# Sixteen gate products inside an attention: pieces in groups of four at every second block, in place of groups of two at each

**Profile.** The page is one execution under the profiler, slowest core; times in us unless marked ns, Lnnn a source line. Parts: engine busy times, 40 slices in busy tenths (PEclk is TensorE's granted clock), DMA queues, the critical chain, the costliest instruction groups (busy, mean ns, idle before and its releaser), DMA issues.

```text
span 1820.0 us, 22915 instructions
## 1 busy us (share of the span) xinstructions
PE 1602.4 (88%) x7904; PEld 1202.8 (66%) x7904; DVE 977.7 (54%) x2217; ACT 748.6 (41%) x1376; POOL 495.1 (27%) x209
## 2 busy tenths in 40 slices
PE   7999898889599999996499999999968799978877
PEld 6876565568378888884377777777737568744445
DVE  7146553282787767677744455444552374156633
ACT  6227665423432323233434445444452332246642
POOL 4542222233145445443021111112102223400002
PEclk9999999999699999998699999999988889979998
DMA  6831111262244555553011111101101122200001
GB/s 195 176 120 36 65 58 53 92 231 93 74 148 160 174 171 173 163 173 116 18 52 35 35 35 46 35 35 42 33 18 35 58 71 70 81 24 1 1 12 58
DMA packets 47345, 148.59 MB, mean 82 GB/s; under 512 B 5766, under 2 KB 8070, under 8 KB 47144
## 3 DMA queue, kind: packets, MB, share of 16 engines
q1 hardware_dynamic: 36328, 112.45, 19.8%
q10 hardware_dynamic: 10944, 35.20, 6.0%
HBM read 141.01 MB, written 6.62 MB: 81 GB/s over the span
## 4 chain that ended last, share of the span: by engine, by line
PE 56%; DVE 11%; issue 4%; ACT 3%; DVEq 1%; ACTq 0%
PE ps L311 29%; PE ps L315 14%; PE ps L1067 3%; PE ps L1103 2%; PE ps L482 2%; PE ps L512 2%; PE ps L501 2%; DVE b_sb L600 1%; DVE xn L1685 1%; DVE sqsum L359 1%; DVE x2l L1677 1%; DVE ropea L1704 1%; PE ps L1079 1%; DVE b_sb L637 1%; PE ps L363 0%
## 5 line engine op out<-in xcount | busy, mean ns | idle before, releaser
L871 POOL TENSOR_TENSOR w_l<-raw,w_h 128x1024 fp32r<-128x1024 f32 (+1 forms) x189 | 475.0, 2514 | 1137.1 <-ACT w_h L296 1137.1
L296 ACT ACTIVATE w_h<-raw 128x1024 fp32r<-128x1024 f32 x189 | 199.7, 1058 | 500.4 <-PE ps L311 448.2
L311 PE MATMUL ps<-x2h,w_h 128*128 128x512 f32 x832 | 248.8, 368 | 47.0 <-DVE x2l L1677 21.5
L311 PE MATMUL ps<-x1h,w_h 128*128 128x512 f32 x584 | 241.5, 414 | 30.8 <-POOL w_l L871 19.4
L311 PE MATMUL ps<-x2h,w_l 128*128 128x512 f32 x832 | 234.6, 351 | 0.0
L315 PE MATMUL ps<-x2l,w_h 128*128 128x512 f32 x832 | 233.9, 350 | 0.0
L311 PE MATMUL ps<-x1h,w_l 128*128 128x512 f32 x584 | 233.5, 400 | 0.0
L315 PE MATMUL ps<-x1l,w_h 128*128 128x512 f32 x584 | 232.9, 399 | 0.0
L311 PEld LDWEIGHTS ps<-x2h,w_h 128*128 128x128 f32 x832 | 134.6, 191 | 93.9 <-issue 48.2
L1637 DVE CUSTOM_DVE_ANT_0 terms<-mraw,crow 128x1024 f32<-128x1024 f32 x96 | 179.3, 1868 | 2.7 <-issue 0.3
L311 PEld LDWEIGHTS ps<-x1h,w_h 128*128 128x128 f32 x584 | 113.2, 194 | 59.2 <-issue 20.1
(11 more groups left out here) (256 smaller groups left out, 2371.3 us busy)
## 6 DMA issues: line engine op xcount, KB each, us to landing
raw<-in_w_mlp SPq DMA_DIRECT2D x64, 512.0 KB, 3.5
mraw<-in_w_mod ACTq DMA_DIRECT2D x51, 512.0 KB, 4.0
raw<-in_w_a SPq DMA_DIRECT2D x32, 512.0 KB, 3.4
raw<-in_w_att SPq DMA_DIRECT2D x25, 512.0 KB, 11.1
raw<-in_w_b SPq DMA_DIRECT2D x20, 512.0 KB, 3.4
raw<-in_w_g SPq DMA_DIRECT2D x16, 512.0 KB, 3.5
gates<-g_stage ACTq DMA_DIRECT2D x16, 256.0 KB, 2.0
raw<-in_w_up SPq DMA_DIRECT2D x8, 512.0 KB, 4.5
```

The costliest lines, as they stand in the source:

```text
L296: nc.scalar.activation(split(u)[0], raw[:, u % RAW], ACT.Copy).then_inc(w_hi, 1)
L311: mm = nc.tensor.matmul(o, w[:, k], xh(k), start=(first and k == k0 and wi == 0), stop=(last and k == k1 - 1 and wi == 1))
L871: nc.gpsimd.tensor_tensor(l[:, ks], raw[:, u % RAW, ks], h[:, ks].bitcast(F32), ALU.subtract).then_inc(w_lo, 1)
```

**Starting point.**

| | before |
|---|---|
| median of three runs | 1821.35 us (1820.37 to 1825.03) |
| profiled execution, its own time | 1821.82 us |
| its span | 1820.0 us |
| PE busy | 1602.4 us (88%) |
| DVE, ACT, POOL busy | 977.7, 748.6, 495.1 us |
| 130 to 345 us: PE, DVE, ACT, POOL busy | 191.34, 109.95, 134.82, 56.65 us |
| ACT split of a weight unit (L296), x189 | 1058 ns each |
| ACT copy of a gate unit (L769), x15 in 130 to 345 us | 598 ns each, 11.9 us idle before them, released by PE |

**Reference program.**

```python
(q_n, kc_n, vc_n, ks_n, vs_n, kw_n, vw_n, g_n,
 q_s, k_s, v_s, gate_a, gate_b) = jnp.split(u @ w_in[l], IN_OFFSETS, axis=-1)
...
o_a = nsa_attention(...)        # 4 query tiles of 128, 8 heads: selected, window, compressed
o_b = swa_sink_attention(...)   # 4 query tiles of 128, 8 heads, a band of 128 and a sink
y = jax.nn.sigmoid(gate_a) * (o_a @ w_up_nsa[l]) + jax.nn.sigmoid(gate_b) * (o_b @ w_up_swa[l])
```

**Modification.** PE makes four gate pieces at each even block and none at an odd one. ACT's reading of the finished unit moves from the fourth block of four to the third, and the tanh and store from the second to the first. Every unit has the same pieces, matmuls and copies as before.

```diff
         def gate_tiles(pe, x):
 
-            for y in (2 * x, 2 * x + 1):
+            for y in range(2 * x, 2 * x + 4) if x % 2 == 0 else ():
                 j, k = divmod(y, KT)
...
             j, k = divmod(x, 4)
-            if k == 3:
+            if k == 2:
                 unit_done(act, U_G + j)
...
-            if k == 1 and j:
+            if k == 0 and j:
                 j -= 1
...
             attn_act(act, A1)
-            for x in range(A1.blk[-1], 4 * N_G + 2):
+            for x in range(A1.blk[-1], 4 * N_G + 1):
                 gate_out(act, x)
```

**Predicted.** PE was taken to bound the attention stage; 21 us of added waits less 5.6 us saved gave 15 net, less some 6 us falling into existing DVE waits: +9 us, 1830 us, range 1820 to 1841.

**Effect.** Slower: a run takes 1.0% more time than it did.

The changed kernel takes 1838.7 us (median of 5 runs, 1833.13 to 1842.97) against 1821.35 us; the ratio, estimated from the single executions, is 1.0101 with a 95% interval of 1.0082 to 1.0120. The profiled execution took 1842.85 us, so it is one of the longer ones; its span is 1841.1 us, 21.1 us longer than before.

What follows compares the result with a forecast made beforehand.

Steps and rivals of the forecast that it cites:

- What bounds the stage: Attention stage: PE bounds it, busy 191 of 215 us, idle only 20.7 us before the transposes; gate pieces hide ACT's copy.
- The inner block: Inner blocks run without a wait in 2.56 us; bare, about 0.3 us of copy uncovered in some 24 odd blocks, 7 us.
- The blocks that open a step: Only the seven odd blocks forming a step of their own were priced higher, 0.9 us each, 6 us; others 0.3 us.
- The unit copy and split ahead of a bare block: ACT's 16 unit copies and splits, now just before a bare block's copy, hold it up by 0.5 us each, 8 us.
- I take some 6 us off: Discount in the attention stage: part of the new waits falls into the 17.8 us PE waited for DVE anyway.
- The 21 us of new waits: Attention stage, total added: 7 us in odd blocks, 6 us in single-block steps, 8 us from unit copies and splits.
- the saved group changes: PE's changes between attention and gate work: 31 groups fewer at 0.18 us each give back 5.6 us.
- The way named to the other side: Rival: new waits nearly all fall into PE's 17.8 us for DVE, saved changes remain, 1816 us; no chance of its own.

**Why the prediction had the direction right and half of the size.**

The forecast was 1830 us, 9 us more than before, with a range of 1820 to 1841. Measured were 1838.7 us: inside the range, and a loss of twice the size. The main cause of the loss of 17.4 us is that blocks without gate pieces leave PE nothing to do while ACT copies the transposed block. PE's waits for that copy rose from 4.0 to 19.2 us in the attention stage, and in the profiled executions nearly the whole loss lies in that stage, which grew from 224.9 to 245.6 us. The lower clock that followed the holes added up to some 6 us, an estimate from the granted clock in the traces.

Runs show the cause. Three pieces in even blocks and one in each odd block brought the waits for the copy down to 1.4 us. That kernel took 1828.72 us, still slower than the 1819.53 us of the kernel before beside it, because PE's waits for DVE's weights rose from 17.8 to 24.1 us where DVE met POOL. With POOL's work in the stage cut to four columns in all three orders, so that it could not disturb DVE, three and one took 1806.84 us against 1807.44 us for the order before the change, while four and none took 1831.98 us. The earlier reading of the unit by ACT, which the change also brought, is not what it takes: with it put back and four and none kept, the kernel took 1838.52 us.

- **What bounds the stage: right.** The prediction named PE, and read that the gate pieces hide ACT's copy. PE's idle time grew by 11.9 us with the same 1137 instructions.
- **The inner block: right.** It expected 0.3 us of uncovered copy in a bare inner block and 0.18 us saved for each group fewer. A block with four pieces took 3.93 us and a bare one 1.29 to 1.34 us, 5.2 to 5.3 us for the pair, against 5.12 us before.
- **The blocks that open a step: missed.** The prediction priced all bare blocks of longer steps at 0.3 us. The first block of such a step has no product behind its transposes; bare, it gave back only 0.54 us (1.88 to 1.34 us) of the 1.4 us of gate work taken out, a price of 0.9 us. Six of them are bare, so the term was some 3.5 us too small. With the groups moved to the odd blocks twelve were, the waits for the copy rose to 24.1 us, and the kernel took 1854.74 us. Those twelve are only part of it: the granted clock of that stage was 0.90.
- **The unit copy and split ahead of a bare block: right in kind, its size open.** The estimate was 16 times 0.5 us, 8 us. With ACT's reading put back to the fourth block and four pieces kept, PE's waits for the copy fell by 9.7 us. The time did not fall (1838.52 us), because PE then waited 24.2 us for DVE in place of 14.2, and DVE was busy 10.6 us longer than in the change. Whether the time would fall with POOL out of the way was not run.
- **"I take some 6 us off": too much.** That part of the new waits was to fall into PE's waits for DVE's weights. Those fell by 3.6 us, from 17.8 to 14.2, and with POOL's work cut only by 1.8 us, from 11.3 to 9.5.
- **The clock: the term that was not in the sum.** The mean granted clock of the stage fell from 0.95 to 0.93. With two levels only (gate matmuls 0.23 us apart at the higher and 0.43 us at the lower), 2 x 0.05 x 224.9 = 22 us were spent at the lower one before and 2 x 0.07 x 245.6 = 34 us after; 12 us more at half speed cost up to 6 us, an estimate. The largest piece stands behind a hole of 3.85 us at the end of the first query tile: there PE was granted 0.52 of its clock from 171 to 181 us, where the kernel before had 1.00. This was read from the traces; no run took the clock's share by itself. It goes with what the first query tile, 8 blocks of 62, cost when it alone had the groups of four: the stage grew by 11.2 us, PE's waits for the copy and for DVE by 5.3 us, and the granted clock was 0.93.

The step that failed is thus the size of two terms: the clock, put at nothing, was worth up to 6 us, and the discount of 6 us came to 3.6 us. The 21 us of new waits came out about right, though not by their parts. The trace counts 15.2 us of them as waits. In a bare block a further 0.2 to 0.3 us pass while transposes or products still count as busy (1.34 us less 0.41 us of transposes is 0.93 us in the opening block, of which 0.69 us are counted; in the inner block 1.29 us less 1.00 us, of which none is), for 31 blocks an estimated 6 to 9 us. As the opening blocks were priced 3.5 us too low, part of that match is luck. For the profiled executions the terms are then 21 to 24 us added, less 5.6 us for the saved group changes (seen at the inner block alone), less 3.6 us, and up to 6 us of clock: 18 to 21 us, where the stage grew by 20.7 us. Up to some 3 us are not assigned.

The way named to the other side, that the new waits vanish in the old ones and leave 1816 us, did not come about: the waits for the copy rose by 15.2 us while those for DVE fell by 3.6.

**What to carry to other kernels.**

Filler work between a producer and the one-buffer copy behind it is worth most where it covers that copy. Grouping it saved 0.18 us here for each change of work and uncovered a copy in each gap, 0.3 us of it in an inner block and 0.9 us in an opening one; one piece of three matmuls left in every gap was enough. Price each gap by its place in the step, since the first block of a step had the least else to do. Put a term for the clock into the sum where the change opens holes in PE's work. When an order is moved, look at what else it triggers in time: in this stage each finished unit starts 3.7 us of POOL's work, and where that meets DVE's weighting the wait comes back under another name.

**What the runs showed of the hardware that was not expected.**

- **DVE stood still for whole POOL instructions.** Operations on 4 columns took 0.17 us alone and 1.61 us beside POOL's subtraction, four weightings took 4.31 us in place of 1.14. With POOL's work cut the kernel before the change ran in 0.9927 of its time (0.9905 to 0.9949), so the meetings and what they drag behind cost some 12 us of 1821. The page of the Trainium skill "SBUF — State Buffer", section "Who interferes with whom", says that a DVE instruction with two inputs in SBUF contends with a GpSimd instruction that reads SBUF, and that in its two-port modes, which `tensor_scalar` can enter, whoever issues first gets the shared pair of ports for the whole instruction and the other blocks. The trace agrees: of ten prolonged operations in the stage of the kernel before, nine end 0.02 to 0.03 us after an instruction of POOL, and the tenth, a weighting, 0.15 us after one.
- **A hole in PE's work is followed by the lower clock at some times and not at others.** In the kernel before, a hole of 3.26 us at 205.9 us was followed by full clock (1.00 from 209 to 219 us) and one of 3.56 us at 284.8 us by a stretch with a part at the lower level (0.66 from 288 to 293 us). In the change with POOL's work cut, the granted clock was 0.50 from 168.3 to 178.5 us, from the end of a hole of 2.39 us on. So the length of the hole alone does not decide it; what does stays open here.
- **The rest of the program, with the same instructions, varied** from 1453.0 to 1464.7 us between the profiled executions of the kernels, with PE's busy time there from 1274 to 1287 us. So a loss in one stage is read from that stage's end, and a total from several runs.
